# Which units of a weight slab get their low parts from accumulating transfers, and which from GpSimd

**Profiler page.** The page is one execution under the profiler, slowest core; times in us unless marked ns, Lnnn a source line. Parts: engine busy times, 40 slices in busy tenths (PEclk is TensorE's granted clock), DMA queues, the critical chain, the costliest instruction groups (busy, mean ns, idle before and its releaser), DMA issues.

```text
span 2543.6 us, 32835 instructions
## 1 busy us (share of the span) xinstructions
PE 2098.7 (83%) x11162; PEld 1495.9 (59%) x11162; DVE 1368.3 (54%) x2201; ACT 792.6 (31%) x1058; POOL 1388.6 (55%) x882
## 2 busy tenths in 40 slices
PE   5989999999899999984678878876777777777776
PEld 4889989998899999984334434422233322323222
DVE  6376676666542222248856746755445444444444
ACT  4556666666356554342011011011100100001000
POOL 2445555455689888756656565644444434333432
PEclk9999999999899999997889989999999999999999
DMA  8888888888656665637999999999999999999997
GB/s 239 205 222 208 224 209 220 223 214 223 183 177 186 186 186 183 218 125 297 359 395 377 387 409 368 390 421 376 422 421 422 422 421 421 422 422 422 422 422 292
DMA packets 295308, 784.77 MB, mean 309 GB/s; under 512 B 16484, under 2 KB 215860, under 8 KB 228660
## 3 DMA queue, kind: packets, MB, share of 16 engines
q0 software_dynamic: 86976, 585.14, 61.6%
q1 hardware_dynamic: 208260, 198.72, 25.2%
HBM read 733.47 MB, written 2.10 MB: 289 GB/s over the span
## 4 chain that ended last, share of the span: by engine, by line
DMA 44%; PE 16%; issue 14%; POOL 12%; DVE 8%; ACT 5%; POOLq 0%; SPq 0%; DVEq 0%; ACTq 0%
DMA mem_b<-in_peer_v,route 20%; POOL wlo L410 10%; DMA gain<-in_peer_u,route 9%; PE ps L741 8%; DMA wlo<-raw_all 7%; DMA raw_all<-in_w_in 6%; PE ps L499 2%; PE ps L501 2%; PE ps L500 2%; ACT whi L772 1%; ACT wlo L774 1%; POOL mem_b L433 1%; DMA mem_a<-in_peer_u,route 1%; DVE gain L1560 1%; DVE mem_a L1469 1%
## 5 line engine op out<-in xcount | busy, mean ns | idle before, releaser
L741 PE MATMUL ps<-mem_b,rinv 128*128 128x512 f32 x1920 | 916.3, 624 | 330.0 <-DMA mem_b<-in_peer_v,route 241.2
L741 PEld LDWEIGHTS ps<-mem_b,rinv 128*128 128x128 f32 x1920 | 361.2, 197 | 866.8 <-issue 474.5
L410 POOL TENSOR_TENSOR wlo<-raw_all,whi 128x1024 fp32r<-128x1024 f32 x264 | 705.4, 2678 | 165.6 <-ACT whi L772 164.9
L499 PE MATMUL ps<-h_split,whi 128*128 128x272 f32 (+1 forms) x2064 | 608.6, 295 | 43.2 <-DMA wlo<-raw_all 24.3
L501 PE MATMUL ps<-h_split,wlo 128*128 128x272 f32 (+1 forms) x2064 | 593.4, 288 | 0.0
L500 PE MATMUL ps<-h_split,whi 128*128 128x272 f32 (+1 forms) x2064 | 592.3, 287 | 0.0
L433 POOL DMA_INDIRECT mem_b<-in_peer_v,route x248 | 277.5, 1119 | 499.1 <-PE ps L741 435.8
L772 ACT ACTIVATE whi<-raw_all 128x1024 fp32r<-128x1024 f32 x356 | 374.6, 1057 | 486.9 <-PE ps L501 348.7
L1560 DVE CUSTOM_DVE_ANT_0 gain<-gain,rows 128x2048 f32<-128x2048 f32 x120 | 284.7, 2373 | 272.1 <-DMA gain<-in_peer_u,route 263.8
L499 PEld LDWEIGHTS ps<-h_split,whi 128*128 128x128 f32 x2064 | 394.3, 191 | 61.9 <-issue 27.1
L500 PEld LDWEIGHTS ps<-h_split,whi 128*128 128x128 f32 x2064 | 394.0, 191 | 5.1 <-issue 4.8
(11 more groups left out here) (253 smaller groups left out, 2030.4 us busy)
## 6 DMA issues: line engine op xcount, KB each, us to landing
raw_all<-in_w_in SPq DMA_DIRECT2D x196, 512.0 KB, 4.7
wlo<-raw_all POOLq DMA_DIRECT2D x92, 512.0 KB, 5.4
raw_all<-in_w_in SPq DMA_DIRECT2D x64, 256.0 KB, 4.7
raw_all<-in_ssd_out SPq DMA_DIRECT2D x32, 512.0 KB, 3.4
raw_all<-in_cf_out SPq DMA_DIRECT2D x32, 512.0 KB, 3.4
raw_all<-in_w_o SPq DMA_DIRECT2D x32, 512.0 KB, 3.5
raw_all<-in_peer_wq SPq DMA_DIRECT2D x32, 512.0 KB, 14.9
mem_b<-in_peer_v,route POOLq DMA_INDIRECT x248, 15.2
```

Source lines behind the costliest of these rows:

```text
L410: pool.tensor_tensor(wlo[q][:, :, :], raw[q][:, :, :], f32(whi[q][:, :, :]), ALU.subtract).then_inc(lo_ready[q], 1)
L499: pe.matmul(o, w_hi, hi, start=(k == 0), stop=False)
L741: last = pe.matmul(v_bank(tile_v, c), diag[b], vbuf[b][:, c * 512:(c + 1) * 512], start=False, stop=False, skip_group_check=True)
```

**Timings so far.**

- median of 3 runs: 2534.18 us (2531.86 to 2548.65)
- profiled execution: own time, span: 2545.54 us, 2543.6 us
- TensorE matmul, VectorE, ScalarE, GpSimd busy: 83%, 54%, 31%, 55%
- stretch 70 to 665 us: TensorE, GpSimd, ScalarE busy: 553.78, 307.71, 362.84 us of 595.00
- the same stretch: granted clock, DMA share: 0.99, 0.87
- stretch 1400 to 2543 us: TensorE busy, DMA share: 868.59 of 1143.00 us, 0.98

**Computes.**

```python
def mixer(u, w_in, ssd_conv_w, ..., w_o):              # u (1, 272, 2048)
    proj = u @ w_in                                    # (2048, 14368) weights, float32
    z, xbc, dt_raw, cf_in, gate_raw = jnp.split(proj, [OFF_Z, OFF_XBC, OFF_DT, OFF_CF], axis=-1)
    xbc = jax.nn.silu(causal_dwconv(xbc, ssd_conv_w, ssd_conv_b))
    ...                                                # chunked SSD by 8 groups of 4 heads
    y = gated_rmsnorm(y.reshape(bsz, L, SSD_D_INNER), z, ssd_norm_w)
    y_ssd = y @ ssd_out
    c = c_val * jax.nn.sigmoid(c_gate)
    c = jax.nn.silu(layer_norm(causal_dwconv(c, cf_dw_w, cf_dw_b), cf_ln_g, cf_ln_b))
    y_cf = c @ cf_out
    return (g_ssd * y_ssd + g_cf * y_cf) @ w_o

def reference(...):
    h = layer_norm(concat(meta, x), ln0_g, ln0_b)
    h = layer_norm(DN_ALPHA * h + mixer(h, ...), ln1_g, ln1_b)
    f = peer(h, ...)       # queries h @ peer_wq, top 16 of 128^2 experts, 8 heads
    h = layer_norm(DN_ALPHA * h + f, ln2_g, ln2_b)
    return h[:, N_META:]
```

**Modification.**

`BY_DMA` decides for which units ScalarE writes the negated copy, for which GpSimd issues an accumulating transfer rather than subtracting, and which semaphore tells that the low part is there.

```diff
 ADD_PAIRS = 2
 S_ADD = S_SSD + 2 * ADD_PAIRS
-BY_DMA = (0, 2)
+BY_DMA = (1, 3)
```

**After the run.** New time over old: 1.0161, so slower.

The changed kernel takes 2581.29 us (2578.14 to 2591.06, 4 runs) against 2538.61 us for the kernel before (4 runs): a ratio of 1.0161, 95% interval 1.0126 to 1.0195, so it is 1.3% to 2% slower, some 41 us (the medians are 42.7 us apart). The profiled execution has a span of 2576.2 us, 32.6 us more than the one before.

What follows compares the result with a forecast made beforehand. The prediction took TensorE to limit the first stage, the only one affected; about +2.2 us net in each of 8 groups made +18 us, so 2552 us, range 2528 to 2582.

Steps and rivals of the forecast that it cites:

- Only the first stage matters, and TensorE is its limit: First stage: TensorE busy 553.78 of 595.00 us; removing every transfer and SiLU wait gains not much over 1%.
- Unit 3's reload comes about 3.2 us later, with a negated copy of 1 us on top, ahead of the SiLU: Fourth slab's unit 3: raw weights near 546.5 us, 3.2 us later; with one more negated copy, SiLU up to 4.2 us late.
- TensorE waits 2 to 4 us more in each group, gets 1 to 1.5 us back from waits for transfers, net +2.2 us: Each first-stage group: TensorE waits 2 to 4 us more, minus 1 to 1.5 us of transfer waits at units 0 and 2.
- The sum, 8 groups of 2.2 us, +18 us: First stage: net about +2.2 us in each of 8 groups gives +18 us, and nothing after that stage.
- The way to the other side: First stage: unit 3's chain runs ahead, absorbing the SiLU's delay; first-unit waits vanish, 1.5 to 2 us per group less: 2520 us.

**Why the kernel became slower, and how the prediction stood to it.**

The change is slower by 1.6%, 2581.29 against 2538.61 us, because the slow way of making a low part (negated copy, accumulating transfer, and only then the reload of the raw weights) came to unit 3, the one that ScalarE handles last before a SiLU on which TensorE waits. In seven of eight groups ScalarE stood 3.95 to 5.07 us for that reload, where it had stood 1.06 to 2.71 us before. TensorE's wait for that SiLU rose from 8.4 to 29.9 us. With the SiLU put ahead of that unit the changed kernel took 2549.39 us, a ratio of 1.0031 for 1.0161. The same move in the kernel before gave 0.9960, so by the times the SiLU's place accounts for 0.9 of the 1.6 points. In the traces it is more: at the end of the first stage (the first matmul on `c_split`, at 847.2 us before and 887.0 after) the two placements are 39.8 us apart, and 5.4 us with the SiLU ahead in both. Within this, a second cost rides on the wait: TensorE comes out of it at half clock. Of the 39.8 us, 20.0 are idle time of TensorE and 19.8 are busy time for the same matmuls.

The forecast was +18 us, 2552 us, with a range of 2528 to 2582. The 2581.29 us measured lie 0.7 us inside its end, and no sum of the prediction leads there, so that much was luck. It gave 0.60 to a time within 1% and 0.36 to a loss of over 1%, which is what came.

Point by point:

- **Only the first stage matters, and TensorE is its limit.** Right. The first stage ended 39.8 us later, and 29.6 of these lie in seven of the eight groups (536.2 us for 506.6). What follows took 1689.2 us for 1696.4. But all such waits together were called worth not much over 1%, and with the transfers at units 1 and 2 the time fell by 1.6%.
- **Unit 3's reload comes about 3.2 us later, with a negated copy of 1 us on top, ahead of the SiLU.** Right in kind, and near in size. From unit 3's high part of one slab to the next it was 13.44 us for 9.18 in the groups compared, 4.3 us more. Two errors of the working offset each other here: it had the negated copy end at 534.2 to 535.2 us, though the high part ahead of it starts at 534.16 and each takes 1.05 us, which gives 536.3, and it took the transfer at 7.25 us, one long case, where the median was 5.4 and the one measured in its place 4.90. With the SiLU put ahead of the negated copy alone, the wait only fell from 29.9 to 23.7 us, so the copy is the smaller part and the reload the larger. The Trainium skill, "TensorE: Matmul & The Clock Gate", section "Architectural detail: the array is 16× 32×32, not 1× 128×128", calls ScalarE's and VectorE's queues strictly first in, first out. The trace agrees: ScalarE stood 4.88 us at the reload with the SiLU behind it.
- **TensorE waits 2 to 4 us more in each group, gets 1 to 1.5 us back from waits for transfers, net +2.2 us.** The net was right: idle time in seven groups rose from 30.2 to 44.6 us, 2.06 us a group. Of its terms, the 2.5 us for the SiLU (25.2 less 7.5 us, over seven) are in the range, but only 0.4 us came back from transfers, and another 0.4 us from a wait for VectorE that the prediction did not have. These make 1.7 us, and the waits of the profile don't account for the rest.
- **The sum, 8 groups of 2.2 us, +18 us.** This is the step that failed. It counts a pause of TensorE as costing its own length, so what the clock takes behind it stands at nothing. All eight pauses, of 2.1 to 4.9 us, were followed at once or within 1.2 us by matmuls at 0.23 us each for 0.12, with a granted clock of 0.50. TensorE's busy time for the same 3752 matmuls rose by 15.3 us in seven groups, 2.2 us a group, as much again as the waiting. With the wait filled by matmuls of no use, busy time without them was 477.4 us for 491.6, and the kernel took 2564.89 us for 2581.29. A group thus cost 4.2 us rather than 2.2. Over the whole first stage the idle time alone grew by 20.0 us, close to the 18 forecast; with 19.8 us of busy time on top, about 41 us were measured.
- **The way to the other side: the SiLU's delay is absorbed and the waits at the slabs' first units vanish.** Half of it exists. With the transfers at units 1 and 2, so that unit 3 stays with GpSimd, the waits for transfers fell from 16.4 to 2.5 us in seven groups and the kernel took 2502.3 us, 1.6% less than before. The prediction took the change as one. It is two moves of opposite sign: unit 0's transfer to unit 1 gains 1.6% by itself, unit 2's to unit 3 then loses 3.3%. In the changed kernel itself the way to 2520 us did not open, as the SiLU's delay was not absorbed.

What stays open: 0.7 points of difference between the two placements with the SiLU ahead in both, of which the two traces show 5.4 us by the end of the first stage. There the changed placement shows another wait of 9.5 us, for SiLUs that stand behind high parts too, but moving those wasn't tried. Nor do the moves add up: with the transfers at units 0 and 3 the kernel was only 0.7% slower, and TensorE waited 23.8 us for VectorE, whose busy time had grown from 342.6 to 408.7 us, rather than for the SiLU. In the trace its long products run beside GpSimd's subtractions, but no run tested that this is why.

**What to carry to other kernels.**

When one of several buffers in rotation is given a slower way of being refilled, look at what stands behind it in the in-order program of the engine that consumes the refill. The slow ones belong where nothing urgent follows (here the middle units), and an activation that frees the matmuls' banks belongs ahead of any wait for a reload. Where a pause of TensorE grows by microseconds, price the matmuls behind it at half clock, by the rows, before summing: here that was as much as the waiting.

**What the runs showed of the hardware that was not expected.**

- Pauses of TensorE inside a busy stage were followed by a granted clock of 0.50 for 2.9 to 5.8 us. In the changed kernel this holds for all eight pauses for the SiLU, of 2.12 to 4.88 us, and for one of 1.86 us for a transfer; behind those of 2.12 and 3.67 us it began only after 0.5 and 1.2 us of matmuls at full clock. In the kernel before, none up to 2.34 us did it in the seven groups, and with the SiLU between unit 3's high part and its negated copy two of 2.95 and 3.00 us didn't either. In the kernel before with the SiLU put first, one of only 1.07 us for a transfer was followed by half clock. The length of the pause alone doesn't settle it.
- 28 matmuls of 272 columns that nobody needs, 3.72 us in each of eight groups, made the changed kernel faster: 2564.89 us for 2581.29.
- Two accumulating transfers of neighbouring units ran no worse than alternating ones: with units 1 and 2 TensorE waited 2.5 us for transfers in seven groups, with units 0 and 2 it waited 16.4 us.
